# Row sums in two buffers, row units in uneven counts, five branch units beside the ring

**Profiler page.** How to read it: one execution, slowest core, us unless ns; L and a number is a source line. 1 busy time by engine, 2 the same in 40 slices (tenths; PEclk the granted TensorE clock), 3 DMA queues, 4 the chain that set the end, 5 groups by cost and what they waited for, 6 DMA issues and landing times.

```text
span 581.2 us, 6224 instructions; the slowest of 8 cores (574.5 to 581.2 us)
## 1 busy us (share of the span) xinstructions
PE 407.0 (70%) x2176; PEld 226.4 (39%) x2176; DVE 313.6 (54%) x755; ACT 216.1 (37%) x362; POOL 243.9 (42%) x197
## 2 busy tenths in 40 slices
PE   4679999999899999999999688100046135135567
PEld 1247865667565665665644346000011011011012
DVE  1668383789789642644551135449489189075000
ACT  4334534675644886786460112020120210021021
POOL 1000302154966628637430002757537567467700
PEclk9899989999999999999999998655559559576959
DMA  8999619763799846784969993999999999999993
GB/s 206 336 332 324 203 43 312 263 215 137 255 320 327 296 151 200 240 281 134 306 206 331 337 295 139 315 322 335 309 313 299 317 330 321 320 315 321 337 334 145
DMA packets 43230, 157.27 MB, mean 271 GB/s; under 512 B 4928, under 2 KB 4928, under 8 KB 43072
## 3 DMA queue, kind: packets, MB, share of 16 engines
q1 hardware_dynamic: 24768, 89.76, 47.9%
q0 software_dynamic: 18432, 67.12, 35.3%
HBM read 156.60 MB, written 0.26 MB: 270 GB/s over the span
## 4 chain that ended last, share of the span: by engine, by line
PE 37%; DMA 19%; DVE 16%; issue 9%; POOL 8%; another core or an unknown queue 6%; ACT 4%; SPq 1%; DVEq 0%; ACTq 0%; POOLq 0%
DMA ring<-units 10%; PE bank L1344 10%; DMA row<-V,idx 6%; PE bank L1253 6%; POOL row L461 6%; PE bank L1659 5%; DVE row L1198 3%; DMA kvw<-kv 3%; PE bank L1296 3%; PE bank L1442 3%; POOL ada L445 2%; PE bank L1565 2%; PE bank L1327 1%; DVE cacc L898 1%
## 5 line engine op out<-in xcount | busy, mean ns | idle before, releaser
L1659 PE MATMUL bank<-row,place 128*64 128x512 f32 x256 | 77.3, 736 | 110.3 <-issue 51.4
L461 POOL DMA_INDIRECT row<-U,idx x64 | 60.6, 946 | 92.7 <-DVE idx L1167 62.9
L425 POOL TENSOR_TENSOR wlo<-ring,whi 128x1024 fp32r<-128x1024 f32 x20 | 47.6, 2382 | 119.8 <-ACT whi L490 119.8
L1659 PEld LDWEIGHTS bank<-row,place 128*64 128x64 f32 x256 | 19.9, 163 | 167.2 <-issue 115.7
L445 POOL TENSOR_TENSOR ada<-ada,ring 128x1024 f32<-128x1024 f32 x28 | 67.5, 2409 | 31.7 <-ACT ring L611 29.7
L461 POOL DMA_INDIRECT row<-V,idx x64 | 61.4, 960 | 40.9 <-issue 22.4
L1198 DVE CUSTOM_DVE_ANT_0 row<-row,h 128x1024 f32<-128x1024 f32 x64 | 76.7, 1263 | 0.0
L1344 PE MATMUL bank<-hTh,whi 128*128 128x512 f32 x160 | 65.3, 408 | 0.0
L898 DVE SCALAR_TENSOR_TENSOR cacc<-bank,pack,cacc 128x511 f32<-128x511 f32 (+2 forms) x60 | 44.9, 748 | 34.2 <-ACT cacc L549 31.8
L1344 PE MATMUL bank<-hTh,wlo 128*128 128x512 f32 x160 | 63.2, 395 | 0.0
L1344 PE MATMUL bank<-hTl,whi 128*128 128x512 f32 x160 | 63.0, 394 | 0.0
(11 more groups left out here) (316 smaller groups left out, 630.1 us busy)
## 6 DMA issues: line engine op xcount, KB each, us to landing
ring<-units SPq DMA_DIRECT2D x153, 512.0 KB, 8.6
xT<-xT SPq DMA_DIRECT2D x4, 512.0 KB, 7.3
kvw<-kv SPq DMA_DIRECT2D x4, 512.0 KB, 18.0
side<-side SPq DMA_DIRECT2D x3, 512.0 KB, 9.1
rows<-rows SPq DMA_DIRECT2D x1, 1024.0 KB, 9.5
row<-U,idx POOLq DMA_INDIRECT x64
row<-V,idx POOLq DMA_INDIRECT x64
gssd<-g_ssd SPq DMA_DIRECT2D x1, 512.0 KB, 4.7
```

Of the source, the lines that this page charges most:

```text
L425: pool.tensor_tensor(wlo[m % 2][:], unit(u), whi[:, m % 2].bitcast(F), ALU.subtract).then_inc(w_lo, 1)
L461: pool.indirect_dma_start(out=rows[n % NB][:], out_offset=None, in_=A[table], in_offset=bass.IndirectOffsetOnAxis(ap=idx[:, s:s + 1], axis ...
L1659: ins = pe.matmul(lo_hi(bank[2], h), place[:, s % 8], rows[n % NB][:, CW * h:CW * h + CW], start=(s == 0), stop=(s == SLOTS - 1))
```

**Timings so far.**

| | before |
|---|---|
| median of 3 runs | 586.22 us (582.67 to 591.35) |
| the profiled execution | 582.98 us, its slowest core (core 1) has a span of 581.2 us |
| spans of the 8 cores | 574.5 to 581.2 us |
| busy on core 1 | PE 407.0, DVE 313.6, ACT 216.1, POOL 243.9 us |
| DMA on core 1 | 157.27 MB, mean 271 GB/s |

**Task.**

```python
mod = silu(c) @ w_ada + b_ada                    # six rows of 1024
sh1, sc1, gt1, sh2, sc2, gt2 = split(mod, 6)
h = rms_norm(x) * (1 + sc1) + sh1
proj = h @ w_in                                  # z, x/B/C, dt, q, k, v, qi, ki, wi, two gates
ssd = group_rms(ssd_chunked(...) * silu(z)) @ w_ssd_br
attn = dsa_attention(...) @ w_attn_br            # 16 heads, top-128 keys
x = x + gt1 * ((sigmoid(gate_s) * ssd + sigmoid(gate_a) * attn) @ w_out)
h = rms_norm(x) * (1 + sc2) + sh2
x = x + gt2 * peer_ffn(h, w_peer_q, subkeys, U, V)   # 8 heads x 16 experts a token: 128 gathered rows of U, 128 of V
```

**Change tried.**

- `ada` becomes two buffers, used by row blocks in turn. The second lies in the upper half of bT, so POOL's first unit of row 1 waits for bT's last readers (`tp_done` 9, `cb_done` 1), and the rows after it for the row before the last.
- The row units of step t are `ROWS_IN[t]` in place of two: one each in steps 3 and 4, three each in 5, 7 and 9 to 12, none in 13 to 15. All 32 are in the stream by step 12. (`scaled_row` leaves out the first unit of each row, which POOL scales itself.)
- The fourth `mod_row` moves from behind the merge's first quarters into step 15.
- `SIDE` has 7 units: br_a 7 and out 0, loaded where the three were, and br_s 11 to 15, loaded ahead of br_a 2 into places of the attention (`pts`, `vt`, `kT`, `pm`, `pexp`) after its last `values`. The second out unit returns to the ring. The ring has 149 units in place of 153.

```diff
@@ -58,6 +58,9 @@
 
 ROW_TILES = (3, 8, 12)
 
+ROWS_IN = (2, 2, 2, 1, 1, 3, 2, 3, 2, 3, 3, 3, 3, 0, 0, 0)
+ROWS_TO = [2 + sum(ROWS_IN[:t]) for t in range(NY + 1)]
+
 ROW_BLOCKS = (("U", 0), ("U", 1), ("V", 0), ("U", 2), ("V", 1), ("U", 3), ("V", 2), ("V", 3))
 GATHERS = [(n, PK * j + i) for n, j in ROW_BLOCKS for i in range(PK)]
 GATHER_AT = {g: i for i, g in enumerate(GATHERS)}
@@ -84,14 +87,15 @@
     u += [("c", 0), ("c", 1), next(tiles), ("c", 2), ("c", 3), next(tiles), next(tiles), next(rows), next(tiles), next(rows)]
     for t in range(NY):
         own = OWN_PRODUCTS[t // 4]
-        u += list(islice(tiles, 1)) + [(own, 2 * (t % 4)), (own, 2 * (t % 4) + 1)] + list(islice(rows, 2))
+        u += list(islice(tiles, 1)) + [(own, 2 * (t % 4)), (own, 2 * (t % 4) + 1)] + list(islice(rows, ROWS_IN[t]))
     u += [("br_a", j) for j in range(8)] + [("br_s", j) for j in range(16)]
     u += [("out", 4 * n + j) for n, j in OUT_UNITS] + [("pq", j) for j in range(8)]
     return u
 
 
 
-SIDE = [("br_a", 7), ("out", OUT_UNITS[0][1]), ("out", OUT_UNITS[1][1])]
+EARLY = [("br_a", 7), ("out", OUT_UNITS[0][1])]
+SIDE = EARLY + [("br_s", j) for j in range(11, 16)]
 ALL_UNITS = unit_names()
 KV_UNITS = [u for u in ALL_UNITS if u[0] == "kv"]
 UNITS = [u for u in ALL_UNITS if u not in SIDE and u not in KV_UNITS]
@@ -192,7 +196,7 @@
 
     whi = at("whi", [P, 2, UW], 117, R)
     wlo = [at("wlo0", [P, UW], 137, R), at("wlo1", [P, UW], 145, R)]
-    ada = at("ada", [P, UW], 133)
+    ada = [at("ada0", [P, UW], 133), at("ada1", [P, UW], 113)]
     st = at("st", [P, CW], 141)
     mT = at("mT", [P, SSD_H, OWN], 149)
     kk = at("kk", [P, NT, KVH + 1, DH], 157)
@@ -228,7 +232,7 @@
     sc2, gt2, g2, xh = (rows2[:, i] for i in range(4))
 
     attnT = at("attnT", [P, 4, P], 194)
-    side = [at("side1", [P, UW], 175), side0, at("side2", [P, UW], 113)]
+    side = [at("side1", [P, UW], 175), side0] + [at(f"side{2 + i}", [P, UW], kb) for i, kb in enumerate((109, 165, 169, 196, 200))]
     mg, mgt, mgT = at("mg", [P, CW], 173), at("mgt", [P, CW], 175), at("mgT", [P, 4, P], 178)
     x1, h2h, h2T = at("x1", [P, CW], 165), at("h2h", [P, CW], 167), at("h2T", [P, 4, P], 169)
     x1sq = at("x1sq", [P, CW], 171)
@@ -384,7 +388,12 @@
                     sp.wait_ge(ix_done, 4)
                     sp.wait_ge(cb_done, 1)
                     sp.wait_ge(w_done, 1)
-                    for n, u in enumerate(SIDE):
+                    for n in range(len(EARLY)):
+                        sp.dma_start(side[n][:], A["side"][n]).then_inc(side_in, 16)
+                if UNITS[i] == ("br_a", 2):
+
+                    sp.wait_ge(pv_done, HH)
+                    for n in range(len(EARLY), len(SIDE)):
                         sp.dma_start(side[n][:], A["side"][n]).then_inc(side_in, 16)
                 if UNITS[i] == ("pq", 0):
 
@@ -434,15 +443,18 @@
                     if k == 0:
                         wait_unit(pool, u)
 
-                        if row:
-                            pool.wait_ge(row_mm, row)
+                        if row >= 2:
+                            pool.wait_ge(row_mm, row - 1)
+                        elif row:
+                            pool.wait_ge(tp_done, 9)
+                            pool.wait_ge(cb_done, 1)
                         else:
                             pool.wait_ge(mod_mm, NK // 2)
-                        pool.tensor_scalar(ada[:], unit(u), cT[:, 0:1], 0.0, ALU.mult, ALU.add).then_inc(row_added, 1)
+                        pool.tensor_scalar(ada[row % 2][:], unit(u), cT[:, 0:1], 0.0, ALU.mult, ALU.add).then_inc(row_added, 1)
                     else:
                         pool.wait_ge(row_scaled, ROW_ORDER[u] - row)
                         pool.wait_ge(row_added, ROW_ORDER[u])
-                        pool.tensor_tensor(ada[:], ada[:], unit(u), ALU.add).then_inc(row_added, 1)
+                        pool.tensor_tensor(ada[row % 2][:], ada[row % 2][:], unit(u), ALU.add).then_inc(row_added, 1)
 
 
             for n, (table, s) in enumerate(GATHERS):
@@ -676,7 +688,7 @@
                     state_copy((t - 5) // 4)
                 silu(4 + t)
 
-                for j in range(2 * t + 2, min(2 * t + 4, 4 * NK)):
+                for j in range(ROWS_TO[t], ROWS_TO[t + 1]):
                     scaled_row(j)
                 if t >= 6 and t % 4 == 2:
                     y_sqrt((t - 6) // 4)
@@ -1235,7 +1247,7 @@
 
                 pe.wait_ge(row_added, NK * (r + 1))
                 for h in range(2):
-                    ins = pe.matmul(lo_hi(bank[b], h), ones[:, 0:64], ada[:, CW * h:CW * h + CW], start=True, stop=True)
+                    ins = pe.matmul(lo_hi(bank[b], h), ones[:, 0:64], ada[r % 2][:, CW * h:CW * h + CW], start=True, stop=True)
                 ins.then_inc(row_mm, 1)
 
             def free(name, j, ins):
@@ -1539,6 +1551,8 @@
                     else:
                         pe.wait_ge(yt_out, t // 4 - 1)
                     mod_row(ROW_TILES.index(t), 6)
+                if t == NY - 1:
+                    mod_row(3, 7)
                 if 0 <= a < HH:
                     values(a)
                 if t >= 5 and t % 4 == 1:
@@ -1587,7 +1601,6 @@
             pe.wait_ge(own_out, 4)
             pe.wait_ge(mg_done, 1)
             quarters(bank[5], mg, (0, 1))
-            mod_row(3, 7)
             pe.wait_ge(mg_done, 2)
             quarters(bank[3], mg, (2, 3))
             for n, j in OUT_UNITS:
```

**After the run.** The kernel now needs 1.3% less time.

The changed kernel took 579.08 us (median of 17 runs, 571.19 to 609.78), beside 583.36 us for the kernel before (17 runs, 579.18 to 593.65). The ratio is 0.9869, with a 95% interval of 0.9831 to 0.9907: 7.6 us, 1.3% faster. Every ratio leaves out the runs in which one die (cores 0 to 3, or 4 to 7) stood at a lower clock and the runs over 1.5% above the fastest of their kernel; five of the changed kernel's (579.95 to 582.39 us) go by the second rule alone, as core 0 ran long in them, and with them its gain is 1.0 to 1.2%. A second measurement, in which none of its six runs was left out, gave 0.9860 (0.9812 to 0.9907).

What follows compares the result with a forecast made beforehand. TensorE was taken to bound the loop, the weight stream the branches, DMA the gathers. Mean gain 5.4 plus a third of core 1's excess gave 6.1, rounded to 6.0: 586.2 - 6.0 = 580.2 us, range 574.5 to 588.

Steps and rivals of the forecast that it cites:

- The bound: Three stages: TensorE bounds the loop, the weight stream bounds branch products to pq units, DMA bounds the gathers.
- Two buffers at nothing: Row sums in the loop: POOL's 10.66 us wait for TensorE goes, costed at nothing because TensorE is busy anyway.
- The first branch: br_a products: with row units done by step 12, the DMA wait of 1.69 us on core 1 goes.
- The five units: Second branch, br_s units beside the ring: 17.0 us without waits, saving 8.0, 4.4 and 8.5 on cores 1, 6, 7.
- rival of side loads in the way: Before the branches: five side loads only move the queue, half the branch gain stays, 584 us; chance 0.06.
- The loop: Cost of uneven rows and the moved mod_row in the loop: +1.7 + 0.2 - 0.5 + 1.0 = +2.4 us.
- Step 10: Step 9's third POOL addition meets DVE operations with two SBUF inputs; TensorE then waits 1.7 us for pts.
- the row product in step 15: Fourth mod_row, moved from the merge into TensorE-bound step 15: +1.0 us there, -0.3 in the merge.
- a quarter of a meeting: Fewer POOL additions beside DVE work in steps 4 and 15: a quarter of 2.0 us, -0.5 on TensorE's path.
- second rival: Loop eats the gain: added scalings on ScalarE, asked for 22.6 us, are paid by TensorE; 587.1 us, chance 0.12.
- The gathers: Final gather stage: a gain common to all cores arrives in full, with DMA share 0.99.
- The third for what one core gains over the others: Gather stage: only a third of one core's lead reaches the end, (7.6 - 5.4)/3 added to 5.4.

Runs made afterwards that it cites:

- side only: Kernel before plus only the five br_s units beside the ring, old row sums kept; ratio 1.0000 to the kernel before, 582.24 us.
- even rows: Changed kernel with two row units in every step from 0 to 14 in place of uneven counts; one run, 578.73 us.
- delay experiment: Changed kernel with 16 more matmuls, result unused, between second branch and merge on every core; two runs that count, 593.73 and 589.13 us.
- last kernel: Changed kernel with the last row product moved into a TensorE wait and counts 2 2 2 1 1 2 3 3 3 2 3 3 3; 0.9792 of kernel before, 575.27 us.

**Why the prediction was right, and where it was off.**

**The bound.** Right. The stream bound the branches, and its waits left them when it got both room and time.

**Two buffers at nothing.** Not tried alone. On core 1 GpSimd no longer waits for TensorE anywhere from 150 to 300 us, as forecast.

**The first branch.** Right: the wait is gone on all cores. The stage became 2.0 us shorter on core 1 (1.7 forecast) and 0.5 in the mean.

**The five units.** Right in size: 17.0 us forecast, 16.9 measured, on every core; 6.8 us in the mean. I had worked it out from the stretch that TensorE ran without waits, so the lower clock behind the waits (1.7 us of the 6.8) was in it without being named. But the argument took the halves as separate, each with its own gain, and they are not: the rows give the queue time, the side buffers room. The rival of side loads in the way did not happen in the changed kernel. It did in "side only", which I had expected to gain in full.

**The loop.** This is the term that was mis-sized: +2.4 us forecast, -0.5 measured, and 0.0 in the steps that the change touches. Step 10 +1.3 (forecast 1.7), step 11 +0.2 (0.2), the row product in step 15 +0.6 (1.0), which the place behind it gave back by 0.1 (0.3). (0.3 of what step 15 spared is the y_norm that meets no addition: with even rows the same stretch took 9.6 in place of 9.3.) Those are near. What failed is the -0.5 for "a quarter of a meeting" in steps 4 and 5: steps 6 and 7 became 1.5 and 0.7 us shorter. I had looked for the meeting beside the mask and priced it at a quarter of VectorE's loss. I had the wait for pts in step 6 in hand, 1.05 us in the earlier trace rows, and did not see that the moved additions change it, that it is up to 2.51 on other cores, nor that on some cores a granted clock of 0.86 follows it. Looking at core 1 alone hid that, as its wait was the shortest of the eight. Two small slips change nothing: the wait of 1.33 us at 260.76 stands in step 12, not in step 11, and ScalarE's 22.6 us in the second rival come to 22.7.

**The gathers.** The common gain arrives in full, as taken, and the delay experiment shows it in the other direction. My first gathers were to be at 352 us on core 1 and 347 on core 6; they were at 344.3 and 342.8. Of core 1's 7.7 us, 4.9 lie ahead of the loop, which started at 119.2 in place of 124.1 us by chance, the rest in the loop; at core 6 the loop began 2.4 us sooner. A forecast of single cores' times needs the start taken out. The third for what one core gains over the others does not hold up. I read it from one profile, in which the gather stage is 0.6 us shorter for each us that a core starts later (a straight line through the eight cores); in the twelve other profiles this slope lies between -0.7 and +0.4, and over all 104 cores it is -0.1. A core keeps most of its lead, with a scatter of several us. The term was worth 0.6 to 0.7 us of the sum.

**The sum.** The branch terms and the merge would have given -7.8 in the mean of the three cores; the loop's +2.4 took it to -5.4 and the third of core 1's excess to -6.0. Measured were -7.6, inside the range, which was wide for the rivals. Without the loop's +2.4 and the -0.6 for the third the sum was -7.8; the stages of the eight cores give -7.4 once the scatter of steps 2 to 4 is left out. So the branch terms carried the forecast, and of the two others one was mis-sized and one has nothing behind it.

**What to carry to other kernels.**

A stream through a ring needs room and time at the same place. Before adding buffers look whether the queue idles in the window just ahead, before freeing the queue look whether there is a buffer to fill. Either alone may not show in the time, so try them together before dropping one. Put loads that nobody waits for where the DMA share is low, never ahead of a load that the critical engine wants next. And compare each wait on all cores, not on the slowest one: the one of 1.05 us on core 1 was up to 2.51 on others, with a lower clock behind it.

**What the runs showed of the hardware.**

- A wait of TensorE of 1.4 to 2.5 us in an otherwise full loop was followed by a granted clock of 0.85 to 0.89 in that step or the next on some cores, not on others with the same wait (core 5 had 1.40 us and 0.86 in step 7, core 2 1.37 and 1.00). Core 6 had even 1.87 us and kept 1.00. At 0.86 to 0.88 us of wait no core of the changed kernel's two profiles lost clock in steps 6 and 7. What tells the cores apart stays open.
- A wait between products costs more than its length even at full clock: on core 6 of the kernel before, five waits in the second branch came with 1.1 us more of busy time at a granted clock of 1.00, as the overlap of the matmuls is lost at each.
- Core 0 had the longest gather stage in many profiles: 228.3 us in the changed kernel, 229.9 with side only, 226.0 before, beside 221 to 222 in the mean of all. In the last kernel it was 223.0 and 219.4. The cause stays open; while it lasts, a gain in the mean of the cores reaches the time only in part.
- The times of one program on one chip scatter with a standard deviation of 2.0 to 2.7 us, and six runs a side left a difference of 3.2 us known to 3.0 only. The mean span of the eight cores scattered by 0.4 to 0.5 us in the same twelve runs, and the table of steps tells such a difference in one.
